# A two-block transformer kernel: the state's output norm regrouped, its gate product on GpSimd, part of w_o's splitting on VectorE

### What does this kernel compute?

```python
def rwkv7_group(...):
    ...
    _, y = lax.scan(rwkv7_step, state0, xs)
    y = jnp.moveaxis(y, 0, 1)
    mu = jnp.mean(y, axis=-1, keepdims=True)
    var = jnp.mean(jnp.square(y - mu), axis=-1, keepdims=True)
    y = ((y - mu) * lax.rsqrt(var + LN_X_EPS) * ln_x_w.astype(jnp.float32).reshape(RWKV_HEADS, RWKV_HEAD)
         + ln_x_b.astype(jnp.float32).reshape(RWKV_HEADS, RWKV_HEAD))
    bonus = jnp.sum(r_h * k_h * r_k.astype(jnp.float32), axis=-1, keepdims=True) * v_h
    y = (y + bonus).reshape(B, S, RWKV_DIM).astype(p_rwkv.dtype)
    return y * g

def second_block(...):
    for l in range(DEPTH):
        ...
        x = x + jnp.concatenate([y_a, y_b], axis=-1) @ w_o[l]
        x = x + peer_ffn(rms_norm_2(x, g_ffn[l]), w_pq[l], sub_keys[l], expert_u[l], expert_v[l])
    return x
```

### What was edited?

It makes four changes. GpSimd makes two products ahead of time: gate times (bias plus bonus), in `ysf`, and gate times weight, in `gtok`; `finish_y` is then the multiplication by the root, one by `gtok` and one addition of `ysf`. Mean and centring become a sum and one fused operation, and the square goes to ScalarE (`square_y`), which now also writes the attention output's squares to `ysq`. The low parts of `w_o` from the fourth piece (index 3) are made on VectorE. `w_o`'s first piece is split once the transposes of the attention weights are done (`mT1_ps`), on ScalarE and GpSimd, ahead of the attention's output norm, and the second piece's low part stands ahead of GpSimd's second root of that norm. On TensorE the transposes of `yB` stand two steps before the end of the first half of the `w_o` product, where they stood behind it.

```diff
--- before.py
+++ after.py
@@ -22,7 +22,7 @@
          ("w_lora", 1, 1024, 0), ("w_rwkv_1", 6, 1024, 1), ("w_mla", 8, 672, 1), ("w_uq", 3, 768, 1), ("w_ukv", 2, 1024, 1), ("w_o", 8, 1024, 1),
          ("w_pq", 16, 1024, 1), ("sub_keys", 2, 1024, 0), ("eu", 128, 1024, 1), ("ev", 128, 1024, 1)]
 ON_POOL = ("w_pq", "w_o", "w_xk", "w_xv", "w_rwkv_0", "w_rwkv_1", "w_mla")
-EU_POOL, LOOKUP = 30, 27
+EU_POOL, LOOKUP, WO_POOL = 30, 27, 3
 CHOICE, GATES, NGRP = 42, 47, 64
 PIECES = [(nm, j, n, sp) for nm, cnt, n, sp in ORDER for j in range(cnt)]
 AT = {nm: i for i, (nm, j, _, _) in enumerate(PIECES) if j == 0}
@@ -37,7 +37,8 @@
 def low(i):
 
     nm, j = PIECES[i][0:2]
-    return ("w_low_pool" if nm in ON_POOL or (nm == "eu" and j < EU_POOL) else "w_low_vec"), i
+    on_pool = (nm in ON_POOL and not (nm == "w_o" and j >= WO_POOL)) or (nm == "eu" and j < EU_POOL)
+    return ("w_low_pool" if on_pool else "w_low_vec"), i
 
 
 KINDS = ("T", "ps", "h", "l", "v", "a", "sq", "ms", "rs", "in", "n", "dg", "dot", "exp", "max", "sub", "sum", "bon")
@@ -425,6 +426,7 @@
         yB = t1.rearrange("p a b -> p (a b)").rearrange("p (t n) -> p t n", t=2)
         yr = junk[:, :].rearrange("p (t n) -> p t n", t=2)
         ysb = pmf[:, 0:1024].rearrange("p (t n d) -> p t n d", t=2, d=64)
+        ysf = pmf[:, 0:1024].rearrange("p (t n) -> p t n", t=2)
         h16 = lambda tb: QK[:, tb, :, :, :].rearrange("p a b c -> p (a b) c")
 
 
@@ -554,9 +556,9 @@
                     for g in range(2):
                         bs[tb, g] = pe.bank(tag, (tb, g))
                 for n, g in RES:
-                    if between and (n, g) == (1, 0):
-                        between()
-                    for tb, q, k in res_steps(n, g):
+                    for at, (tb, q, k) in enumerate(res_steps(n, g)):
+                        if between and (n, g, at) == (0, 1, 6):
+                            between()
                         wh, wl, i = weight(W, 4 * n + 2 * g + q)
                         cs = slice(k * 512, k * 512 + 512)
                         kt = 2 * pairs[n][q] + k
@@ -1300,9 +1302,10 @@
                 act.wait_ge(f"raw{i % NRAW}", i)
                 if TURN[i] >= NSP:
                     act.wait_ge("w_used", SPLIT[TURN[i] - NSP])
-                if AT["w_o"] <= i < AT["w_o"] + NSP:
+                if i == AT["w_o"]:
+                    act.wait_ge("mT1_ps")
+                if AT["w_o"] < i < AT["w_o"] + NSP:
                     act.wait_ge("mo_ps", 1)
-                    act.wait_ge("ya")
                 act.act(whl(i)[0], wraw(i), ACT.Copy).then_inc("w_high", i)
             w = Splits(high)
             t_junk = [("own_act", 0)]
@@ -1575,13 +1578,13 @@
                     act.wait_ge("mT1_ps", j)
                     act.act(MT1[:, j * 2:j * 2 + 2, :, :], act.ps("mT1", j)[:, :].rearrange("p (a k b) -> p a k b", a=2, k=2), ACT.Copy).then_inc("mT1", j)
                     yield
+                w.end = len(PIECES)
+                w.upto(AT["w_o"])
                 for qb in range(2):
                     yield
                     act.wait_ge("mo", qb)
-                    act.act(Mx[:, qb * 512:qb * 512 + 512].rearrange("p (a b) -> p a b", a=8), yA[:, qb, :].rearrange("p (a b) -> p a b", a=8),
-                            ACT.Square).then_inc("ya_sq", qb)
-                    yield
-                w.end = len(PIECES)
+                    act.act(ysq[:, qb * 8:qb * 8 + 8, :], yA[:, qb, :].rearrange("p (a b) -> p a b", a=8), ACT.Square).then_inc("ya_sq", qb)
+                    yield
                 w.upto(AT["w_o"] + 2)
                 yield
                 for nm, key in (("GB", None), ("GK", None), ("tok", ("b", 1)), ("tok", ("k", 1))):
@@ -1616,6 +1619,10 @@
                     act.act(yr[ps, b_, :].rearrange("p (i r d) -> p i r d", r=2, d=64)[:, :, r, :],
                             act.ps("y", (b_, r))[ps, 0:256].rearrange("p (i d) -> p i d", d=64), ACT.Copy).then_inc("y_in", (b_, r))
 
+            def square_y(tb):
+                act.wait_ge("y_sub", tb)
+                act.act(ysq[:, tb * 8:tb * 8 + 8, :], yr[:, tb, :].rearrange("p (n d) -> p n d", d=64), ACT.Square).then_inc("yy_sq", tb)
+
             m = turns.part["m"]
             next(m)
             next(m)
@@ -1624,12 +1631,14 @@
             next(m)
             next(m)
             take_y(1)
+            square_y(0)
             turns.end("m")
-            for j in range(4):
+            square_y(1)
+            for j in range(3):
                 w.past("w_o", j)
             act.wait_ge("yo_ps", 1)
             to_T("yb", yhB[0], 4, None)
-            for j in range(4, 8):
+            for j in range(3, 8):
                 w.past("w_o", j)
 
 
@@ -2196,7 +2205,7 @@
                     dve.tt(o, dve.ps("mo", qb)[:, :].rearrange("p (a b) -> p a b", a=8), bc(mst[:, qb, 2, :], 2, 64), ALU.mult).then_inc("mo", qb)
                     yield
                     dve.wait_ge("ya_sq", qb)
-                    dve.after(dve.red(mst[:, qb, 0, :], Mx[:, qb * 512:qb * 512 + 512].rearrange("p (a b) -> p a b", a=8), ALU.add).own())
+                    dve.after(dve.red(mst[:, qb, 0, :], ysq[:, qb * 8:qb * 8 + 8, :], ALU.add).own())
                     dve.ts(mst[:, qb, 1, :], mst[:, qb, 0, :], 1.0 / 64, 1e-6, ALU.mult, ALU.add).then_inc("ya_ms", qb)
                     yield
                     dve.wait_ge("ya_rs", qb)
@@ -2247,41 +2256,27 @@
                 dve.wait_ge("Ut_ps", b_)
                 dve.ts1(Ut[:, b_, :], dve.ps("Ut", b_)[:, :], -1.0, ALU.mult).then_inc("Ut", b_)
 
+
+
+            y8 = [yr[:, tb, :].rearrange("p (n d) -> p n d", d=64) for tb in range(2)]
+            yst_ = lambda i, tb: yst[:, i, tb * 8:tb * 8 + 8]
+
+            def center_y(tb):
+                dve.wait_ge("y_sum", tb)
+                dve.after(dve.red(yst_(0, tb), y8[tb], ALU.add).own())
+                dve.stt(y8[tb], bc(yst_(0, tb), 2, 64), -1.0 / 64, y8[tb], ALU.mult, ALU.add).then_inc("y_sub", tb)
+
+            def spread_y(tb):
+                dve.wait_ge("yy_sq", tb)
+                dve.after(dve.red(yst_(1, tb), ysq[:, tb * 8:tb * 8 + 8, :], ALU.add).own())
+                dve.ts(yst_(1, tb), yst_(1, tb), 1.0 / 64, 64e-5, ALU.mult, ALU.add).then_inc("y_ms", tb)
+
             def finish_y(tb):
-                y8 = yr[:, tb, :].rearrange("p (n d) -> p n d", d=64)
-                q8, st = ysq[:, tb * 8:tb * 8 + 8, :], lambda i: yst[:, i, tb * 8:tb * 8 + 8]
-                dve.wait_ge("y_sum", tb)
-                v = dve.red(st(0), y8, ALU.add).own()
-                yield
-                dve.after(v)
-                dve.after(dve.ts1(st(0), st(0), 1.0 / 64, ALU.mult).own())
-                v = dve.tt(y8, y8, bc(st(0), 2, 64), ALU.subtract).own()
-                yield
-                dve.after(v)
-                v = dve.tt(q8, y8, y8, ALU.mult).own()
-                yield
-                dve.after(v)
-                v = dve.red(st(1), q8, ALU.add).own()
-                yield
-                dve.after(v)
-                dve.ts(st(1), st(1), 1.0 / 64, 64e-5, ALU.mult, ALU.add).then_inc("y_ms", tb)
-                yield
                 dve.wait_ge("y_rs", tb)
-                v = dve.tt(y8, y8, bc(st(1), 2, 64), ALU.mult).own()
-                yield
-                dve.after(v)
-                v = dve.tt(yr[:, tb, :], yr[:, tb, :], rows[:, 1024:1536], ALU.mult).own()
-                yield
-                dve.after(v)
-                v = dve.tt(yr[:, tb, :], yr[:, tb, :], rows[:, 1536:2048], ALU.add).own()
-                yield
-                dve.after(v)
-                dve.wait_ge("y_bon", tb)
-                v = dve.tt(y8, y8, ysb[:, tb, :, :], ALU.add).own()
-                yield
-                dve.after(v)
-                dve.wait_ge("gt")
-                dve.tt(yB[:, tb, :], yr[:, tb, :], gtok[:, tb, :], ALU.mult).then_inc("yb", tb)
+                dve.wait_ge("y_wg")
+                dve.after(dve.tt(y8[tb], y8[tb], bc(yst_(1, tb), 2, 64), ALU.mult).own())
+                dve.after(dve.tt(yr[:, tb, :], yr[:, tb, :], gtok[:, tb, :], ALU.mult).own())
+                dve.tt(yB[:, tb, :], yr[:, tb, :], ysf[:, tb, :], ALU.add).then_inc("yb", tb)
 
             def take_u(c):
                 b_, ps = c // 2, slice(64 * (c % 2), 64 * (c % 2) + 64)
@@ -2328,27 +2323,23 @@
             next_state(2)
             sum_y(0)
             take_u(3)
-            f0, f1 = finish_y(0), finish_y(1)
-            for _ in range(5):
-                next(f0)
+            center_y(0)
+            spread_y(0)
             sum_y(1)
             turns.end("m")
-            for _ in range(5):
-                next(f1)
-            run(f0)
-            run(f1)
-            for n, g in RES:
-                w.past("w_o", 4 * n + 2 * g)
-                if (n, g) == (1, 0):
-                    pass
-                w.past("w_o", 4 * n + 2 * g + 1)
-                if (n, g) == (0, 1):
-                    to_T("yb", yhB, 4, None)
```

(33 more changed lines are left out.)

### Where does the old version spend its time?

The page is one execution under the profiler, slowest core; times in us unless marked ns, Lnnn a source line. Parts: engine busy times, 40 slices in busy tenths (PEclk is TensorE's granted clock), DMA queues, the critical chain, the costliest instruction groups (busy, mean ns, idle before and its releaser), DMA issues.

```text
span 1548.3 us, 24882 instructions
## 1 busy us (share of the span) xinstructions
PE 1466.4 (95%) x10282; PEld 1312.7 (85%) x10282; DVE 1049.2 (68%) x1829; ACT 723.2 (47%) x1193; POOL 259.7 (17%) x129
## 2 busy tenths in 40 slices
PE   7999989999998868979999999999999999999998
PEld 5897787998877757868999999999998888888886
DVE  5666455665458888673599799999954555555554
ACT  4564353554353534234544444444444444444443
POOL 0036000000024610157787000000000000000000
PEclk9999999999999988889999999999999999999999
DMA  7534443455543310034566644444455666666663
GB/s 271 202 100 133 133 143 103 157 191 191 190 151 115 112 67 2 1 96 137 176 187 188 187 150 150 148 143 147 151 170 157 190 189 187 187 187 190 189 190 123
DMA packets 64879, 235.25 MB, mean 152 GB/s; under 512 B 7424, under 2 KB 7680, under 8 KB 64512
## 3 DMA queue, kind: packets, MB, share of 16 engines
q1 hardware_dynamic: 63904, 231.60, 47.6%
q10 hardware_dynamic: 864, 2.08, 0.4%
HBM read 232.60 MB, written 1.05 MB: 151 GB/s over the span
## 4 chain that ended last, share of the span: by engine, by line
PE 83%; DVE 11%; ACT 3%; issue 1%; DMA 1%; POOL 0%; ACTq 0%; DVEq 0%
PE ps L130 82%; DVE junk L145 1%; PE ps L139 1%; DVE spl L145 1%; DVE prep L145 1%; ACT spl L142 1%; DVE pm L145 1%; DMA raw<-in_w_in_a 1%; DVE be L145 1%; DVE pm L154 1%; DVE hx L145 1%; ACT QK L142 1%; DVE pR L145 1%; DMA par<-in_par 1%; DVE zs L145 0%
## 5 line engine op out<-in xcount | busy, mean ns | idle before, releaser
L130 PE MATMUL ps<-xhl,spl 128*128 128x256 f32 x4944 | 607.5, 283 | 5.1 <-POOL spl L145 3.2
L130 PEld LDWEIGHTS ps<-xhl,spl 128*128 128x128 f32 x4944 | 592.5, 189 | 8.1 <-POOL spl L145 4.0
L142 ACT ACTIVATE spl<-raw 128x1024 fp32r<-128x1024 f32 (+1 forms) x435 | 454.2, 1048 | 307.2 <-PE ps L130 288.1
L145 DVE TENSOR_TENSOR spl<-raw,spl 128x1024 fp32r<-128x1024 f32 (+1 forms) x343 | 417.4, 1222 | 238.7 <-ACT spl L142 237.1
L130 PE MATMUL ps<-spl,Wr 128*128 128x512 f32 x1536 | 360.0, 397 | 3.3 <-DVE Wr L145 3.3
L130 PEld LDWEIGHTS ps<-spl,Wr 128*128 128x128 f32 x1536 | 291.4, 190 | 71.7 <-DVE Wr L145 3.6
L145 POOL TENSOR_TENSOR spl<-raw,spl 128x1024 fp32r<-128x1024 f32 (+1 forms) x92 | 227.5, 2486 | 287.5 <-ACT spl L142 287.0
L142 ACT ACTIVATE Wr<-GE 128x256 fp32r<-128x256 f32 x128 | 53.3, 417 | 184.9 <-PE ps L130 184.9
L142 ACT ACTIVATE GE<-ps 128x256 f32<-128x256 f32 (+42 forms) x176 | 56.9, 326 | 126.6 <-DVE GE L145 109.9
L145 DVE TENSOR_TENSOR Wr<-GE,Wr 128x256 fp32r<-128x256 f32 x128 | 54.3, 425 | 82.6 <-ACT Wr L142 82.6
L130 PE MATMUL ps<-spl,ahl 128*128 128x512 f32 x384 | 90.1, 396 | 0.0
(11 more groups left out here) (338 smaller groups left out, 1174.6 us busy)
## 6 DMA issues: line engine op xcount, KB each, us to landing
raw<-in_eu SPq DMA_DIRECT2D x128, 512.0 KB, 3.5
raw<-in_ev SPq DMA_DIRECT2D x128, 512.0 KB, 4.3
raw<-in_w_up SPq DMA_DIRECT2D x32, 512.0 KB, 3.6
raw<-in_w_down SPq DMA_DIRECT2D x32, 512.0 KB, 4.3
raw<-in_w_in_a SPq DMA_DIRECT2D x16, 512.0 KB, 5.7
raw<-in_w_pq SPq DMA_DIRECT2D x16, 512.0 KB, 3.5
raw<-in_w_rwkv SPq DMA_DIRECT2D x14, 512.0 KB, 4.1
raw<-in_w_in_t SPq DMA_DIRECT2D x8, 512.0 KB, 3.9
```

What stands on the lines that cost most here:

```text
L130: return Done(self, self.e and self.e.matmul(out, l, r, start=st, stop=sp))
L142: return Done(self, self.e and self.e.activation(out, a, f, bias=bias, scale=scale, accum_out=acc))
L145: return Done(self, self.e and self.e.tensor_tensor(out, a, b, op))
```

### How long did it take before?

| | before |
|---|---|
| median of three runs | 1541.65 us (1540.61 to 1550.52) |
| profiled execution: time, span | 1550.4 us, 1548.3 us |
| TensorE matmul busy | 1466.4 us (95%) |
| VectorE busy | 1049.2 us (68%) |
| ScalarE busy | 723.2 us (47%) |
| GpSimd busy | 259.7 us (17%) |
| chain that ended last | TensorE 83%, VectorE 11%, ScalarE 3% |
| mean granted clock of TensorE | 0.972 |

### What was expected?

The prediction took TensorE (95% busy) to bound the kernel. TensorE would leave the w_o stage 9 to 10 us sooner, with all work behind it moving along: 1541.65 less 9.5 is 1532 us, range 1526 to 1540.

### Did it help?

Change in run time: -0.37%.

The change makes the kernel a little faster: 1541.91 us (median of 20 runs, 1536.08 to 1546.89) against 1547.68 us for the kernel before (20 runs, 1540.61 to 1552.16), a ratio of 0.9963 with an interval of 0.9953 to 0.9974. That is 5.7 us, by the interval 4.0 to 7.3. The larger number of runs puts the kernel before 6 us above the median of three, 1541.65, from which the prediction subtracted.

What follows compares the result with a forecast made beforehand.

Steps and rivals of the forecast that it cites:

- TensorE's wait for the state's output: w_o stage: transposes of the state's output wait 7.28 us for VectorE; after the change they hardly wait.
- VectorE is late because of GpSimd: State's norm: four VectorE operations stretched beside GpSimd's low parts, 2.90 us against about 0.71, some 8.5 us in all.
- the second half of the `w_o` product starts 8.7 us earlier: w_o stage on TensorE: second half starts near 682.5 instead of 691.20 and ends near 694.
- the price of the early split: Attention norm: low part 1 ahead of GpSimd's second root makes VectorE's next state slip by about 1 us.
- The late root: GpSimd, attention norm: low part 1 runs from 656.2 to 658.6, so the second root ends at 660.2.
- The stretched operation: VectorE's multiplication by the attention norm's second root: priced at its undisturbed time, with no stretching by low parts.
- The clock: TensorE's granted clock behind a standstill for the state: the prediction had no term for it.
- The base: Whole kernel: time before the change taken as 1541.65 us, from which 9.5 was subtracted to give 1532.

### Why the change gave more than nothing and less than predicted

The kernel became 5.7 us faster because TensorE's wait of 7.28 us for the state's output went. It did not gain more because the early split (pieces 1 and 2 of `w_o` split, and piece 1's low part made, before the attention's output norm is done) put a new standstill of 2.77 us on TensorE, with half the clock for 17 us behind it; with these two pieces split later the gain is 12.7 us. "The stretch" below is the part of each trace from the matmuls of the solved keys to the transposes of the next norm: 61.0 us before, 58.5 after.

**The cause of the gain: VectorE's end of the state's norm no longer runs beside GpSimd's low parts.** In the kernel before, GpSimd made four low parts of `w_o` in 10.68 us while VectorE did the last steps of the state's output norm, and 128x512 operations of VectorE with both inputs in SBUF took 2.7 to 2.9 us instead of 0.69. TensorE waited 7.28 us for the result. After the change these operations took 0.69 us, and the wait was gone. With the low parts alone put back on GpSimd, the last three took 2.88, 2.77 and 2.71 us again, TensorE waited 3.31 us, and the stretch grew from 58.5 to 64.7 us. The regrouped norm has a smaller share: with it and the new place of the transposes added to the early split, and the low parts still on GpSimd, the stretch went from 67.2 to 64.7 us. How these two share the 2.4 us was not measured. The Trainium skill, page "SBUF — State Buffer", section "Who interferes with whom", says that a VectorE instruction with two SBUF inputs contends with a GpSimd instruction that reads SBUF. The traces agree: in the version with GpSimd's root put first, three operations of VectorE ran in turn beside two low parts, and the two with both inputs in SBUF took 2.83 and 2.11 us instead of 0.69 and 0.42, while the one between them, with one input in PSUM, took 0.41 us, against 0.42 in the kernel before.

**What the prediction had right.** It said that TensorE's wait for the state's output ends this stage, that VectorE is late because of GpSimd, and that with GpSimd at rest the second half of the `w_o` product starts 8.7 us earlier. With pieces 1 and 2 of `w_o` split only after the attention norm and all else as changed, all of this holds: the second half started 37.3 us into the stretch; the times named in the prediction put it at 38.9, the kernel before had it at 47.6, and the changed kernel itself, with its early split, at 46.3. That version took 0.9918 of the time before, 12.7 us less.

**The step that failed: the price of the early split.** The prediction said that the second root of the attention norm, now behind a low part on GpSimd, makes VectorE's next state slip by about 1 us. By its own times the state slips by 1.9 us (the root ends 2.3 us later, and VectorE had 0.4 us to spare); about 1 us is what would have reached TensorE, which had 0.9 us of other work left. The next state slipped by 3.7 us, and the whole cost was 8.9 us of the stretch: 58.47 us in the changed kernel and 49.55 us with the two pieces split later. By the times it was 7.0 us (ratios 0.9963 and 0.9918). The term failed in three parts:

- *The late root.* Predicted at 2.3 us and found at 2.26 us. But with the root put first and the splits left early, the stretch was 58.23 us, hardly shorter, since GpSimd then began the low parts sooner and met two operations with both inputs in SBUF instead of one.
- *The stretched operation.* The prediction priced the multiplication by that root at its undisturbed time. GpSimd began low part 2 right behind the root, and the multiplication took 2.82 us instead of 0.69. The same effect had been used in the prediction for the state's norm, some 15 us later in the same trace, and was not looked for here. With the delay of the root it left TensorE standing still for 2.77 us, where the prediction saw about 1.
- *The clock.* At the end of that standstill TensorE's granted clock fell from 1.00 to 0.50 and stayed there for 17 us; matmuls that took 1.95 us took 3.62. Of the 8.9 us, 2.9 are the later restart; 4.3 come between the restart and the attention output's transposes, 1.9 between these and the second half, and about 0 behind that. With the standstill filled by useless matmuls and VectorE as late as before, the clock stayed at 1.00 and the stretch was 54.8 us, though the filling itself held the state up for another 2.4 us: all of its excess over 49.55 us is the later restart. The prediction's sum has no term for the clock.

The early split alone, put into the kernel before together with that of the first piece, lengthened the stretch from 61.0 to 67.2 us, and its time by 2.6 us (interval 0.2 to 5.1).

**The base.** The prediction took 9.5 us off 1541.65 us, the median of three runs; two of the three were by chance among the fastest that this kernel shows. Over 20 runs the kernel before takes 1547.68 us. The 9.5 us off that base give 1538.2 us, inside the range of 1526 to 1540; the measured 1541.9 lies above it. Both errors were needed to miss the range, but the size of the gain, 5.7 us for 9.5, is off on any base.

**What stays open.** By the two traces the stretch shrinks by 2.5 us, by the times the kernel gains 4.0 to 7.3. For the version with the later splits trace and time agree (11.4 and 12.7 us; interval 10.7 to 14.9), and so they do with the standstill filled (6.2 and 6.0 us). The changed kernel and the early split alone, which both have the clock at 0.50 behind the standstill, come out 3.2 and 3.5 us better in time than in their one trace; the version with the root first, which has it too, agrees within its interval (2.8 us by the trace, 2.2 to 6.8 by the times). So the price of the clock is read from traces: in time, filling the standstill gained nothing (0.9961 against 0.9963). That the clock stays up or comes back sooner in other executions would fit, but is not shown. The changed kernel was traced once, and the four traces of kernels that have this standstill, 2.36 to 2.78 us long, all have the clock at 0.50 for about 17 us. Outside the stretch the traces differ by several microseconds: what lies ahead of it took 635.7 to 643.6 us, what lies behind it 840.9 us in the trace of the changed kernel and 842.5 to 844.9 in the seven others, with the clock falling at a wait of 3.35 us in those seven and not in the first. One trace each cannot tell how often each of these happens.

### What carries over to other kernels?

Before an engine's work is moved earlier, look at what the other engines do at the new place, and price every operation there at its time beside that work, not at its time alone: here two low parts, moved ahead, did to an earlier chain of VectorE the harm that four others had done to its last one. A short standstill of TensorE is to be priced with the clock behind it; here a restart 2.9 us later became 8.9 us of the stretch. And where a change has several parts, time the part that moves work earlier by itself: without the early split of two pieces the rest was worth 12.7 us instead of 5.7. A profile of one execution can also differ from the next by the clock alone, far from the change; here that was 2.9 of the 8.5 us between the two spans.

### What did the runs show of the hardware?

The granted clock fell some 0.6 us before a standstill of 2.77 us ended, and stayed at 0.50 for 17 us, though TensorE was busy again from 660.57 us, first with the state's matmuls, then with transposes, and from 672.63 us with the matmuls of `w_o`; it rose at 677. In the kernel before the standstill was longer, 7.28 us, but the time at 0.50 shorter, about 10 us from 683.5 to 693.7; the `w_o` matmuls had begun again at 691.20, so that some 2.5 us of them ran at the lower level.

The same standstill does not always have the same effect. In all eight traces TensorE waits 3.35 us for an operation of VectorE (`Wr`), about 478 us behind the stretch. At it or just behind it the clock went to 0.50 for 6.8 us in six of them and for 3.4 us in one (the version with the later splits), and stayed at 1.00 in the trace of the changed kernel.
